# Sparse attention of a prompt and of eight samples as one block of eight rounds

## The chip, the cores and the metric

The kernel runs on one core of a Trainium2 chip. The metric is the device time of one execution in microseconds; the median of three runs is quoted. One more execution was recorded by the hardware profiler, and all rows below are from it.

## The reference

A decoder trunk of two layers for a prompt of 256 tokens and for 8 sampled sequences of 8 new tokens each, with 1024 past tokens in pages of 128. The second (odd) layer mixes tokens by sparse attention with 16 query heads in 4 groups of 4, each group with one key/value head of 64. Each query sees three branches, and their results are mixed by gates:

```python
    s_c = einsum('bqhgd,bnhd->bhgqn', q, kc) * scale + bias_2d(dist_c)      # compressed blocks
    p_c = masked_softmax(s_c, dist_c >= 0)
    o_c = einsum('bhgqn,bnhd->bqhgd', p_c, vc)
    imp = einsum('bhgqn,nj->bhqj', p_c, cover)                              # importance of selected blocks
    _, idx = lax.top_k(score, min(SLC_TOPN, n_sel))
    kg, vg = ks_t[bi, hi, idx], vs_t[bi, hi, idx]                           # the chosen blocks
    p_s = masked_softmax(einsum('bqhgd,bhqkd->bhgqk', q, kg) * scale + b_s, ...)
    o_s = einsum('bhgqk,bhqkd->bqhgd', p_s, vg)
    p_w = masked_softmax(einsum('bqhgd,bkhd->bhgqk', q, kw) * scale + bias_2d(dist_w), ...)   # window of 512
    o_w = einsum('bhgqk,bkhd->bqhgd', p_w, vw)
    return g[..., 0:1] * o_c + g[..., 1:2] * o_s + g[..., 2:3] * o_w
```

The prompt group has no past: 256 tokens, two query tiles of 128. For a sample the keys are 1024 past rows from its 8 pages, a window buffer of 512 and 8 new rows. Among the outputs are the window buffers of the samples, moved on by 8 rows (`o_wink`, `o_winv`).

## The kernel before

The odd layer runs as a series of blocks, one after the other: `project_stage` (the projections), `qk_norms` (norms of queries and keys, compression of the prompt's keys, gates), `sparse_prompt`, `sparse_sample`, `out_stage` (output projection), then the feed-forward. In a block each engine has its own instruction list, and semaphores order them: an engine waits until a semaphore has reached a count. SyncE (SP) and GpSimd (POOL) issue DMAs; each has a queue of its own. Weights of all stages come through `ring`, four slots of 2 MB that SyncE refills when `low_done` says that a slot has been read.

`sparse_prompt` works through 8 batches (t, v): t is the query tile, v the key/value head, and the 4 heads of its group go together. TensorE's order is `scores(n+1)` (L2482 and the compressed L2484, into PSUM banks 0 to 4), `turn(n)` (transposes of the weights, L2501, banks 5 and 6 in turn) and `values(n)` (L2517, L2520, bank 7). VectorE adds the bias from the table B1 (L2577), takes the maximum (L2583) and scales the exponentials by gate over sum (L2599); ScalarE takes the exponentials (L2537) and copies the transposes out of PSUM (L2550). SyncE issues, in this order, the 32 loads of B1 from `bias_rows` (L2463), the first sample's keys KS0 and window keys KW0 (L1826, L1829), and two copies from memory to memory for `o_wink` and `o_winv`. Nothing follows them in this block.

`sparse_sample` works through the 8 samples, with TensorE's order `scores(b+1)` and `values(b)`. `scores` multiplies the queries QB (built by ScalarE, L2820) by the compressed keys (L2752), by the pages KS and the window KW in column tiles of 32 (L2762) and by the new keys (L2764, L2768), and waits for VectorE's compressed weights for the importance (L2773). VectorE adds biases (L2896, L2897), drops the least important block (L2902 to L2912) and takes maxima (L2913, L2914); ScalarE takes exponentials (L2831, L2832). `values` transposes (L2787), lets ScalarE copy out (L2841), and multiplies by the values VS, VW and VN (L2800); then L2804 turns the result for OT. KS and KW have two buffers each, VS one. SyncE's list sets the order of the loads:

```python
load(sp, 1, "keys", (page_in[1], 1))
load(sp, 0, "first values", (first_values_in, 0))
with sp.Fori(1, NB // 2) as g:
    for i in range(2):
        load(sp, 2 * g + i, "keys", (page_in[i], i), (logit_ready.sem, logit_ready.at(i - 1) + 2 * g))
        load(sp, 2 * g + (i - 1), "first values", (first_values_in, 0),
             (out_ready.sem, out_ready.at(i - 1) + 2 * g))
```

The keys of a sample wait for the scores two samples before, the values for the values matmuls of the sample before. GpSimd first builds `same_q` and `block_no`, then loads the second half of the values, VW and VN in the same manner. In `qk_norms` SyncE loads weights of the compression (w1p and others), stores rows, writes the gates to memory (`gate_rows`) and gathers them as GS in 16 transfers.

Of the kernel before, what the change touches and what calls it, by code (L numbers as in the profile page):

```python
# [23 lines left out]
P = 128  # L24
# [135 lines left out]
def build(nc, io):  # L160
    ctx = ExitStack()
    with ctx:
# [603 lines left out]
        def out_stage(layer, n0, OT):  # L766
# [3 lines left out]
            with ExitStack() as stage:  # L770
# [91 lines left out]
        def project_stage(layer, n00, kinds, tail_w, tail_cols, tail_dst, tail_rows, early, ada_from, n_ada):  # L862
# [5 lines left out]
            with ExitStack() as stage:  # L868
# [11 lines left out]
                def _(sp):  # L880
# [7 lines left out]
                    for j in range(n):  # L888
                        if n0 + j + RING < NSLOT:
                            sp.wait_ge(low_done.sem, low_done.at(2 * j + 2))  # L890
                            fetch(sp, n0, 0, j)
# [893 lines left out]
        def odd_stage(n0):  # L1785
            with ExitStack() as whole:
                OT = sb("OT1", [P, KT, NT], F32, whole)
                n1 = odd_heads(n0, OT)
                return out_stage(1, n1, OT)

        def odd_heads(n0, OT):
            with ExitStack() as stage:
                def tile(name, shape):
# [19 lines left out]
                          for h in range(16)]  # L1813
                n1 = project_stage(1, n0, [(True, Q2[:, 0:4, :]), (True, Q2[:, 4:8, :]), (True, kcvc[:]),
                                           (True, kskw[:]), (False, vsvw)], w_gt, 48, GT, True, early,
                                   ADA_EVEN + 12 + ADA_LATE[0], ADA_LATE[1])
                Bw = tile("Bw", [P, WIN + LS])
                qk_norms(Q2, kskw, kcvc, vsvw, GT, GS, Bs, Bw, qkg, OT, KC, VC)

                KS = [tile("KS0", [P, NPG, 2, P])]  # L1820
                KW = [tile("KW0", [P, 2, WIN])]

                def load_first_keys(sp):
                    for p in range(NPG):
                        page = sp.value_load(pages[0:1, p:p + 1], min_val=0, max_val=NPOOL - 1)
                        sp.dma_start(KS[0][:, p, :, :].rearrange("p a n -> p (a n)"),  # L1826
                                     io["slc_kT"][bass.ds(page, 1), :, :].rearrange("a p n -> p (a n)"))\
                            .then_inc(page_in[0].sem, 16)
                    sp.dma_start(KW[0][:].rearrange("p t n -> p (t n)"),  # L1829
                                 io["win_kT"][0:1, :, :].rearrange("a p n -> p (a n)")).then_inc(page_in[0].sem, 16)  # L1830
                sparse_prompt(Q2, kskw, vsvw, GT, KC, VC, OT, load_first_keys)
                sparse_sample(Q2, kskw, vsvw, GS, Bs, Bw, KC, VC, OT, KS, KW, pages)
                return n1

# [392 lines left out]
        def qk_norms(Q2, kskw, kcvc, vsvw, GT, GS, Bs, Bw, qkg, OT, KC, VC):  # L2227


            with ExitStack() as stage:  # L2230
# [17 lines left out]
                def _(sp):  # L2248
# [6 lines left out]
                    sp.dma_start(io["new_rows"][1], vsvw[0:64, 2, :]).then_inc(loads.sem, 16)  # L2255
                    sp.wait_ge(act_step.sem, act_step.at(1))
# [9 lines left out]
                    sp.wait_ge(loads.sem, loads.at(32 + 256))  # L2266

# [146 lines left out]
            loads.close(32 + 256)  # L2414
            mlp_in.close(80)
# [14 lines left out]
        def sparse_prompt(Q2, kskw, vsvw, GT, KC, VC, OT, load_first_keys):  # L2430

            BATCHES = [(t, v) for t in range(2) for v in range(4)]
            with ExitStack() as stage:
                def tile(name, shape):
                    return sb(name, shape, F32, stage)
                B1 = tile("B1", [P, 16, 256])
                zs = [tile(f"zs{i}", [P, 8, 256]) for i in range(2)]
                zc = [tile(f"zc{i}", [P, 4, 16]) for i in range(2)]  # L2440
                mx = tile("mx", [P, 2, 12])
                sm = tile("sm", [P, 2, 12])
                pT = H[:].rearrange("p k n -> p (k n)").rearrange("p (s g q) -> p s g q", s=5, g=4)
                block = stage.enter_context(nc.Block(no_gpsimd_drain=True))

                def shape(t):
                    return P * (t + 1), 7 if t == 0 else 15

                def rounds(t):

                    out = [(2 * br + kt, 4 * br, kt * P) for br in range(2) for kt in range(t + 1)]
                    return out + [(4, None, 0)]
                first_round = []
                for t, v in BATCHES:
                    first_round.append(sum(len(rounds(t2)) for t2, _ in BATCHES[:len(first_round)]))

                @block.sync
                def _(sp):

                    f = io["bias_rows"].tensor  # L2460
                    for h, n, sig in ((0, 4, loads), (4, 12, table_in)):
                        for a in range(16):
                            sp.dma_start(B1[8 * a:8 * a + 8, h:h + n, :],  # L2463
                                         bass.AP(f, 8 * h * NDIST + DIST_HI - 128 - 8 * a,
                                                 [[NDIST - 1, 8], [8 * NDIST, n], [1, 256]])).then_inc(sig.sem, 16)
# [651 lines left out]
```

## Time and profile before

| | us |
|---|---|
| median of 3 runs (lowest, highest) | 1971.27 (1965.73, 1981.54) |
| profiled execution, its own time | 1977.11 |
| its span, first to last instruction | 1975.5 |
| `sparse_prompt` (1404.2 to 1551.5) | 147.3 |
| `sparse_sample` (1551.5 to 1693.7) | 142.2 |
| TensorE busy in the whole span | 1739.8 (88%) |
| VectorE, ScalarE, GpSimd busy | 839.8, 696.1, 120.1 |

Times in the rows are in us from the span's start unless marked ns. PE is TensorE's matmuls, PEld its weight loads, DVE VectorE, ACT ScalarE, SPq the DMA issues of SyncE. A granted clock of 1.0 is 2.4 GHz, of 0.5 it is 1.2 GHz. The two blocks that the change concerns are 15% of the span.

### The profile page before, as it was taken

Reading aid. Unit: us, or ns where it says so; the run is one execution under the profiler, and the core shown is the slowest. Engines: PE = TensorE matmul, PEld = TensorE weight load, DVE = VectorE, ACT = ScalarE, POOL = GpSimd, SP = SyncE. Lnnn points to the kernel's source line nnn. Section 1 sums busy time; section 2 is a strip of 40 time slices with the busy share of each in tenths; the row PEclk is TensorE's granted clock in tenths of the full one; section 3 lists DMA queues with packets and bytes.
Section 4 is the critical chain, followed back from the end, with each engine's and each line's share of the span. In section 5 each row is a group of like instructions: output and inputs, shape, how many; then the busy total and the mean of one; then the engine's idle time right before and its main releaser. Section 6 shows DMA issues by size and latency. Waiting matters only on the chain. (4 is left out here: it accounts for less than half of the span.)

```text
span 1975.5 us, 34686 instructions
## 1 busy us (share of the span) xinstructions
PE 1739.8 (88%) x14084; PEld 1572.5 (80%) x14084; DVE 839.8 (43%) x1111; ACT 696.1 (35%) x1039; POOL 120.1 (6%) x249
## 2 busy tenths in 40 slices
PE   6999999999645679999999999998689577899998
PEld 4779999989523468999989999897567344799998
DVE  3464443452432355343354444531135256454433
ACT  4353333243322124332343333434234233343332
POOL 3310000000133000000000000000000122000000
PEclk9999999999867569999999999998558688899999
DMA  9956665453479016666344343553340355343430
GB/s 321 392 191 278 256 260 202 171 215 129 157 258 340 25 67 234 261 260 261 133 186 185 142 157 142 180 197 130 59 183 1 97 177 177 118 171 133 166 128 28
DMA packets 71563, 354.10 MB, mean 179 GB/s; under 512 B 12194, under 2 KB 35634, under 8 KB 55123
## 3 DMA queue, kind: packets, MB, share of 16 engines
q1 hardware_dynamic: 59794, 317.60, 43.3%
q0 software_dynamic: 11648, 34.81, 5.3%
q8 instruction: 86, 1.41, 0.3%
q14 instruction: 35, 0.28, 0.0%
HBM read 344.69 MB, written 15.94 MB: 183 GB/s over the span
## 5 line engine op out<-in xcount | busy, mean ns | idle before, releaser
L457 DVE TENSOR_TENSOR sb_Wlow<-sb_ring,sb_Whigh 128x2048 fp32r<-128x2048 f32 x136 | 311.8, 2292 | 280.4 <-ACT sb_Whigh L454 280.4
L454 ACT ACTIVATE sb_Whigh<-sb_ring 128x2048 fp32r<-128x2048 f32 x136 | 260.1, 1912 | 161.0 <-PE PS L580 158.6
L580 PE MATMUL PS<-sb_Hhigh,sb_Whigh 128*128 128x320 f32 x1360 | 231.6, 313 | 0.5 <-DVE sb_Wlow L457 0.5
L580 PE MATMUL PS<-sb_Hlow,sb_Whigh 128*128 128x320 f32 x1360 | 228.0, 310 | 0.0
L580 PE MATMUL PS<-sb_Hhigh,sb_Wlow 128*128 128x320 f32 x1360 | 227.1, 309 | 0.0
L580 PEld LDWEIGHTS PS<-sb_Hhigh,sb_Whigh 128*128 128x128 f32 x1360 | 207.3, 189 | 4.8 <-issue 3.8
L580 PEld LDWEIGHTS PS<-sb_Hlow,sb_Whigh 128*128 128x128 f32 x1360 | 207.7, 189 | 0.0
L580 PEld LDWEIGHTS PS<-sb_Hhigh,sb_Wlow 128*128 128x128 f32 x1360 | 206.4, 188 | 0.0
L677 ACT ACTIVATE sb_S<-PS 128x320 f32<-128x320 f32 x88 | 38.5, 438 | 439.6 <-PE PS L580 428.2
L731 DVE TENSOR_TENSOR sb_S<-sb_S,PS 128x320 f32<-128x320 f32 x88 | 42.9, 488 | 268.1 <-ACT sb_S L677 268.1
L580 PE MATMUL PS<-sb_Ghigh,sb_Whigh 128*128 128x320 f32 x704 | 118.9, 309 | 0.0
L580 PE MATMUL PS<-sb_Ghigh,sb_Wlow 128*128 128x320 f32 x704 | 118.8, 309 | 0.0
L580 PE MATMUL PS<-sb_Glow,sb_Whigh 128*128 128x320 f32 x704 | 118.8, 309 | 0.0
L580 PEld LDWEIGHTS PS<-sb_Glow,sb_Whigh 128*128 128x128 f32 x704 | 107.2, 188 | 0.0
L580 PEld LDWEIGHTS PS<-sb_Ghigh,sb_Whigh 128*128 128x128 f32 x704 | 107.2, 188 | 0.0
L580 PEld LDWEIGHTS PS<-sb_Ghigh,sb_Wlow 128*128 128x128 f32 x704 | 107.2, 188 | 0.0
L457 DVE TENSOR_TENSOR sb_PWlow<-sb_ring,sb_PWhigh 128x2048 fp32r<-128x2048 f32 x22 | 50.4, 2291 | 86.0 <-ACT sb_PWhigh L454 86.0
L289 PE MATMUL PS<-sb_ring,sb_silu_c 128*32 128x128 f32 x2304 | 72.7, 280 | 3.5 <-PEq L529 1.4
L289 PEld LDWEIGHTS PS<-sb_ring,sb_silu_c 128*32 128x32 f32 x2304 | 62.9, 112 | 12.6 <-issue 12.1
L454 ACT ACTIVATE sb_PWhigh<-sb_ring 128x2048 fp32r<-128x2048 f32 x22 | 42.1, 1915 | 80.3 <-PE PS L911 80.3
L2129 DVE TENSOR_TENSOR sb_Clow<-sb_C,sb_Chigh 128x1024 fp32r<-128x1024 f32 x32 | 39.0, 1224 | 59.6 <-ACT sb_Chigh L2057 59.5
L2482 PE MATMUL PS<-sb_kskw,sb_Q 64*128 64x128 f32 (+1 forms) x128 | 44.4, 493 | 13.5 <-DVE sb_zc L2579 8.0
(446 smaller groups left out, 2357.3 us busy)
## 6 DMA issues: line engine op xcount, KB each, us to landing
sb_ring<-w_slots SPq DMA_DIRECT2D x119, 2048.0 KB, 7.7
sb_s_K<-sb_kT SPq DMA_DIRECT2D x32, 256.0 KB, 6.3
sb_s_K<-sb_kT POOLq DMA_DIRECT2D x32, 256.0 KB, 5.7
sb_s_V<-sb_v SPq DMA_DIRECT2D x32, 256.0 KB
sb_s_V<-sb_v POOLq DMA_DIRECT2D x32, 256.0 KB, 5.5
sb_KS<-slc_kT SPq DMA_DIRECT2D x64, 128.0 KB, 2.2
sb_C<-cmp_k SPq DMA_DIRECT2D x32, 128.0 KB, 7.5
sb_C<-cmp_k POOLq DMA_DIRECT2D x32, 128.0 KB, 6.2
```

Source lines behind the costliest of these rows:

```text
L289: mm = nc.tensor.matmul(PS[32 * m:32 * m + 32, bank, 0:P], silu_c32[:, k, :], ring[:, r, k, m * P:(m + 1) * P], start=(k == 0), stop=(k == ...
L454: nc.scalar.activation(Ws[0][:, b], columns, ACT.Copy).then_inc(high_done.sem, 1)
L457: nc.vector.tensor_tensor(Ws[1][:, b], columns, Ws[0][:, b], ALU.subtract).then_inc(low_done.sem, 1)
L580: mm = nc.tensor.matmul(to, Ws[w][:, b, q % KT, i, :], ins[x][:, q, :], start=(first and a == 0 and q == tiles[0]), stop=(last and a == 2 ...
L677: nc.scalar.activation(S[:, p % 2, :], PS[:, 2 * (p % 2), 0:NT], ACT.Silu)\
L731: nc.vector.tensor_tensor(S[:, p % 2, :], S[:, p % 2, :], PS[:, 2 * (p % 2) + 1, 0:NT], ALU.mult)\
L2129: nc.vector.tensor_tensor(part_of(Cs[1], q), columns(q), part_of(Cs[0], q), ALU.subtract)\
L2482: nc.tensor.matmul(PS[:, 2 * br + g // 2, (g % 2) * 256:(g % 2) * 256 + nk], q, kskw[r, 2 * br + v // 2, 0:nk], start=True, stop=True)
```

## The change

`sparse_prompt` and `sparse_sample` become one block, `sparse_both`, of rounds n = -1 to 7; a round takes sample n+1 (scores) and sample n (values) beside prompt batch n+1 and batch n. A prompt batch is now (t, vp, gp): two key/value heads on the two halves of the rows by two of their query heads. PSUM is split: banks 0 to 3 belong to the samples, 4 to 7 to the prompt. Additions of a bias with a maximum after it become one `tensor_tensor_reduce`. Sample scores use column tiles of 64. VectorE makes a part of the samples' PSUM copies, and the copy of the compressed values (L2838) is gone. The loops are unrolled. KS and KW have one buffer. B1 and the prompt's scores `zs_p` lie in two slots of the weight ring, so `project_stage` leaves two refills out and `out_stage` issues them first. B1 and the first sample's keys are loaded in `qk_norms`, on SyncE's queue between the write of `new_rows` and that of `gate_rows`. The window copies go into the new block behind the first values.

```diff
-        def out_stage(layer, n0, OT):
+        def out_stage(layer, n0, OT, held=0):
...
                 def _(sp):
+                    for j in range(held):
+                        fetch(sp, n0 - held, 0, j)
...
+                def load_first(sp):
+                    for a in range(16):
+                        sp.dma_start(B1[8 * a:8 * a + 8, :, :],
+                                     bass.AP(f, DIST_HI - 128 - 8 * a, [[NDIST - 1, 8], [8 * NDIST, 16], [1, 256]]))\
+                            .then_inc(table_in.sem, 16)
+                    load_keys(sp, KS, KW, pages, 0)
+                qk_norms(Q2, kskw, kcvc, vsvw, GT, GS, Bs, Bw, qkg, OT, KC, VC, load_first)
+                sparse_both(Q2, kskw, vsvw, GT, GS, Bs, Bw, KC, VC, OT, KS, KW, VS, pages, B1, zs_p)
...
+        def load_keys(eng, KS, KW, pages, b, used=None):
+            for p in range(NPG):
+                page = eng.value_load(pages[0:1, b * NPG + p:b * NPG + p + 1], min_val=0, max_val=NPOOL - 1)
+                if p == 0 and used is not None:
+                    eng.wait_ge(*used)
+                eng.dma_start(KS[:, p, :, :].rearrange("p a n -> p (a n)"),
+                              io["slc_kT"][bass.ds(page, 1), :, :].rearrange("a p n -> p (a n)")).then_inc(page_in[0].sem, 16)
+            eng.dma_start(KW[:].rearrange("p t n -> p (t n)"), io["win_kT"][b:b + 1, :, :].rearrange("a p n -> p (a n)"))\
+                .then_inc(page_in[0].sem, 16)
...
                     sp.dma_start(io["new_rows"][1], vsvw[0:64, 2, :]).then_inc(loads.sem, 16)
+                    load_first(sp)
                     sp.wait_ge(act_step.sem, act_step.at(1))
...
+                    for b in range(NB):
+                        if b:
+                            load_keys(sp, KS, KW, pages, b, (s_keys.sem, s_keys.at(b)))
+                        load_values(sp, b, range(HALF), first_values_in, (s_out.sem, s_out.at(b)) if b else None)
+                        if b == 0:
+                            store(sp, io["o_wink"], io["win_k"][:, LS:WIN, :])
+                            store(sp, io["o_winv"], io["win_v"][:, LS:WIN, :])
...
+                        for bank, keys in ((0, KS[:, 0:4]), (1, KS[:, 4:8]), (2, None)):
+                            for t in range(2):
+                                r = slice(64 * t, 64 * t + 64)
+                                nc.tensor.matmul(PS[r, bank, :], QB[:, t, r], KW[:, t, :] if keys is None else
+                                                 keys[:, :, t, :], start=True, stop=True)
...
+                    for n in range(-1, N):
+                        nxt = n + 1
+                        if nxt < N:
+                            sample_scores(nxt)
+                            prompt_scores(nxt, 0)
+                            sample_importance(nxt)
+                        if n >= 0:
+                            sample_turns(n)
+                            prompt_turns(n)
+                            sample_values(n)
+                        if nxt < N:
+                            prompt_scores(nxt, 1)
+                        if n >= 0:
+                            prompt_values(n)
+                            sample_back(n)
...
+                    def biased(b):
+                        i, st = b % 2, stats[b % 2]
+                        dve.wait_ge(s_keys.sem, s_keys.at(b + 1))
+                        nc.vector.tensor_tensor_reduce(out=zw[i][:, WIN:NW], in0=zwn, in1=Bw[:, WIN:NW], scale=1.0,
+                                                       scalar=NEG, op0=ALU.add, op1=ALU.max, accum_out=st[:, 5:6])
+                        nc.vector.tensor_tensor_reduce(out=zw[i][:, 0:WIN], in0=zwp, in1=Bw[:, 0:WIN], scale=1.0,
+                                                       scalar=NEG, op0=ALU.add, op1=ALU.max, accum_out=st[:, 4:5])
+                        nc.vector.tensor_tensor_reduce(out=zs[i][:, PAST:NS], in0=zsn, in1=Bs[:, PAST:NS], scale=1.0,
+                                                       scalar=NEG, op0=ALU.add, op1=ALU.max, accum_out=st[:, 8:9])
+                        nc.vector.tensor_tensor(zs[i][:, 0:PAST], zsp, Bs[:, 0:PAST], ALU.add).then_inc(s_evac.sem, 1)
...
+                    for n in range(-1, N):
+                        nxt = n + 1
+                        if nxt < N:
+                            compressed_max(nxt)
+                            prompt_max(nxt, 0)
+                            compressed_weights(nxt)
+                            biased(nxt)
+                        if n >= 0:
+                            sample_copies(n)
+                        if nxt < N:
+                            chosen_max(nxt)
+                            prompt_max(nxt, 1)
+                        if n >= 0:
+                            prompt_outs(n)
+                            sample_outs(n)
+                        if nxt < N:
+                            sample_weights(nxt)
+                            prompt_weights(nxt)
```

`sample_scores` begins with waits for its keys (`page_in`) and for QB; `sample_importance(b)` waits for `s_pc` (compressed weights) and `s_evac` (the last addition of `biased`); `s_keys` is signalled by the last score matmul and `s_out` by the last values matmul of a sample. `load_values` loads pages of VS as before. In `prompt_max(n, br)` there are four `tensor_tensor_reduce` of 128 or 256 columns for a branch, and for br = 0 four of 7 or 15 columns. ScalarE's order in a round is `compressed_exp`, `prompt_exps(.,0)`, `sample_copies`, `prompt_copies`, `queries`, `sample_exps`, `prompt_exps(.,1)`.

## Rows read from the trace of the kernel before

**Rows 1.** Span and mean granted clock of the core.
```profile
core 0: 1975.5 us, clock 0.904
```

**Rows 2.** Windows: us, busy of the five engines (count), PEclk, DMA share, GB/s.
```profile
1404.20:1551.50 147.30, 122.22 (x576) 94.04 (x576) 56.62 (x96) 56.41 (x224) 0.00 (x0) 0.65 0.27 82
1551.50:1693.70 142.20, 93.57 (x1392) 53.62 (x1392) 72.03 (x176) 43.37 (x128) 32.69 (x60) 0.77 0.56 168
1445.00:1475.00 30.00, 28.65 (x107) 20.50 (x106) 10.11 (x24) 11.94 (x54) 0.00 (x0) 0.50 0.48 207
1475.00:1480.00 5.00, 5.00 (x19) 4.09 (x18) 1.90 (x1) 0.60 (x1) 0.00 (x0) 0.50 0.00 0
1500.00:1538.00 38.00, 32.38 (x216) 24.91 (x214) 20.77 (x32) 22.71 (x85) 0.00 (x0) 0.99 0.01 1
```

**Rows 3.** Waits in both blocks: us in total, times, longest.
```profile
DVE sb_zs L2577 <- DMA sb_B<-bias_rows: 21.1, 2, 13.2
```

**Rows 4.** Timeline of SyncE's issues, 1355 to 1440: start, us, instruction, count.
```profile
1358.02 0.33 SPq L2250 DMA_DIRECT2D sb_w1p<-cmp_w  x1
...
1363.82 0.64 SPq L2257 DMA_DIRECT2D gate_rows<-sb_GT  x1
1372.59 5.54 SPq L2262 DMA_DIRECT2D sb_GS<-gate_rows  x16
...
1404.23 13.53 SPq L2463 DMA_DIRECT2D sb_B<-bias_rows  x32
1418.90 8.18 SPq L1826 DMA_DIRECT2D sb_KS<-slc_kT  x8
```

**Rows 5.** DMA issues, 1355 to 1440: count, KB each, median us to landing.
```profile
o_wink<-win_k SPq DMA_DIRECT2D x1, 4032.0 KB
...
sb_w1p<-cmp_w SPq DMA_DIRECT2D x1, 2048.0 KB, 8.1
...
sb_b1p<-cmp_b SPq DMA_DIRECT2D x1, 1.0 KB, 7.7
```

**Rows 6.** Timeline of TensorE's matmuls in the sample block.
```profile
1598.59 1.10 PE L2800 MATMUL PS<-sb_VS,sb_pT 128*32 128x64 f32 x64 [1.04 <-ACT sb_pT L2846]
...
1600.43 0.32 PE L2800 MATMUL PS<-sb_H,sb_pT 63*32 63x64 f32 x8
...
1604.83 1.11 PE L2752 MATMUL PS<-sb_KC,sb_QB 128*128 x4 [2.91 <-DMA sb_KW<-win_kT]
```

**Rows 7.** Timeline of SyncE's issues in the sample block.
```profile
1601.16 3.83 SPq L2681 DMA_DIRECT2D sb_VS<-slc_v  x4
1606.31 8.59 SPq L2681 DMA_DIRECT2D sb_KS<-slc_kT  x8
1615.08 0.33 SPq L2686 DMA_DIRECT2D sb_KW<-win_kT  x1
```

**Rows 8.** DMA issues, 1570 to 1640.
```profile
sb_KW<-win_kT SPq DMA_DIRECT2D x4, 512.0 KB, 3.3
```

**Rows 9.** Timeline of a round's scores on TensorE: first scores, importance.
```profile
1572.90 1.11 PE L2752 MATMUL PS<-sb_KC,sb_QB 128*128 x4 [8.61 <-ACT sb_QB L2820]
...
1580.14 0.41 PE L2773 MATMUL PS<-sb_H 128*128 128x63 f32 x2
```

**Rows 10.** Groups by line and form, both blocks: count, busy us, mean ns, idle before.
```profile
L2501 PE MATMUL PS<-sb_ident,sb_zs 128*128 128x128 f32 x96 | 20.0, 379 | 10.5 <-DVE sb_zc L2600 9.8 <-ACT sb_H L2550 0.6
L2482 PE MATMUL PS<-sb_kskw,sb_Q 64*128 64x128 f32 x64 | 19.2, 453 | 13.5 <-DVE sb_zc L2579 8.0 <-PEq L2230 5.4
...
L2537 ACT ACTIVATE sb_zs<-sb_zs,sb_mx 128x256 f32<-128x256 f32 x32 | 15.8, 494 | 4.8 <-DVE sb_mx L2586 4.8
...
L2599 DVE TENSOR_TENSOR sb_zs<-sb_zs,sb_sm 128x2048 f32<-128x2048 f32 x4 | 9.2, 2292 | 0.1
...
L2577 DVE TENSOR_TENSOR sb_zs<-PS,sb_B 128x1024 f32<-128x1024 f32 x4 | 4.9, 1220 | 25.6 <-DMA sb_B<-bias_rows 21.1 <-PE PS L2484 4.5
```

**Rows 11.** Timeline of GpSimd at the start of the sample block.
```profile
1552.56 3.68 POOL L2709 TENSOR_SCALAR_AFFINE_SELECT sb_H<-sb_H 128x128 f32<-128x128 f32 x9
```

More of the change, by code:

```diff
@@ L1815, in odd_heads @@
                                            (True, kskw[:]), (False, vsvw)], w_gt, 48, GT, True, early,
-                                   ADA_EVEN + 12 + ADA_LATE[0], ADA_LATE[1])
+                                   ADA_EVEN + 12 + ADA_LATE[0], ADA_LATE[1], 2)
                 Bw = tile("Bw", [P, WIN + LS])
[L1818 to L1830, printed above, removed]
@@ L2453, in sparse_prompt @@
[L2453 to L2465, printed above, removed]
-                    load_first_keys(sp)
-                    store(sp, io["o_wink"], io["win_k"][:, LS:WIN, :])
-                    store(sp, io["o_winv"], io["win_v"][:, LS:WIN, :])
@@ L2666, in sparse_sample, with shape @@
+                zsn = PS[:, SMALL, 128:128 + LS]
+                zwn = PS[:, SMALL, 136:136 + LS]
+                out_p = PS[:, SMALL, 192:256]
+                back_p = PS[:, SMALL, 256:256 + P]
                 block = stage.enter_context(nc.Block(no_gpsimd_drain=True))
                 BUILT = 12
-                def load(eng, b, what, sig, used=None):
-                    i = sig[1]
-                    src = io["slc_kT"] if what == "keys" else io["slc_v"]
-                    span = {"keys": range(NPG), "first values": range(HALF), "values": range(HALF, NPG)}[what]
+                def shape(n):
+                    t = BATCHES[n][0]
+                    return P * (t + 1), 7 if t == 0 else 15
@@ new lines, in rounds, with heads, load_values @@
+                def rounds(n):
+                    out = [(2 * br + kt, 4 * br, kt * P) for br in range(2) for kt in range(BATCHES[n][0] + 1)]
+                    return out + [(4, None, 0)]
+                first_round = [sum(len(rounds(m)) for m in range(n)) for n in range(N + 1)]
+                def heads(n):
+                    t, vp, gp = BATCHES[n]
+                    return [(vv, gg, 2 * vp + vv, 2 * gp + gg) for vv in range(2) for gg in range(2)]
+                def load_values(eng, b, span, sig, used=None):
@@ L2693, in _ @@
                 @block.sync
                 def _(sp):
-                    load(sp, 1, "keys", (page_in[1], 1))
-                    load(sp, 0, "first values", (first_values_in, 0))
-                    with sp.Fori(1, NB // 2) as g:
-                        for i in range(2):
-                            load(sp, 2 * g + i, "keys", (page_in[i], i), (logit_ready.sem, logit_ready.at(i - 1) + 2 * g))
-                            load(sp, 2 * g + (i - 1), "first values", (first_values_in, 0),
-                                 (out_ready.sem, out_ready.at(i - 1) + 2 * g))
@@ L2849, in first @@
[L2849 to L2859 removed]
+                            .then_inc(s_exp.sem, 1)
```

708 lines of the change are left out of this document (348 added, 360 removed).

## The prediction, before the change was run

> **What bounds the kernel now.** I first read the spans [rows 1]: the profiled execution has a span of 1975.5 us inside a run of 1977.11 us, 5.8 us above the median of 1971.27, so a step worth less than 6 us is inside what one run differs from another. Then the windows by stage [rows 2]: the prompt block takes 147.3 us with TensorE busy 122.2, the sample block 142.2 us with TensorE busy 93.6. Together they are 289.5 us, and TensorE is idle in 73.7 of them. The granted clock is 0.65 and 0.77, so much of the work runs at 1.2 GHz and less at 2.4. VectorE is busy 128.7 us in the two, ScalarE 99.8. No engine fills its time, which is the room the change can work with.
>
> Then the waits. In the prompt block VectorE waits 21.1 us for the bias table B1 [rows 3]. SyncE's timeline [rows 4] shows why: the 32 bias transfers are issued only when the block begins (1404.23). Behind them on the same queue come the eight pages of KS0 (8.18 us of issuing), KW0, and the two window copies. The copies are 2 x 4032 KB [rows 5], 8.26 MB; at the 207 GB/s of the windows of [rows 2] that is 39.9 us, and the last window there, with DMA share 0.00, shows that they ended at 1475. So they began near 1436, behind everything queued earlier, and used a share of 0.48, that is 8 of the 16 engines. They hinder nobody now, since nothing is queued after them before 1551.5.
>
> In the sample block the chain to look at is the one through SyncE's queue. The values of one sample end at 1600.43 + 0.32 = 1600.75 [rows 6]. SyncE waited for that to overwrite VS: it then issues four value pages (1601.16), eight key pages (1606.31) and KW (1615.08) [rows 7], and a KW issue lands after 3.3 us [rows 8]. Sum from values' end to keys landed: 1615.08 + 3.3 - 1600.75 = 17.6 us. TensorE's L2752 at 1604.83 waited 2.91 us for KW [rows 6], so this chain is already just as long as the round of about 16 us that it has to fit into. It fits because the keys that follow values(b) there are those of sample b+2.
>
> **The change, part by part.** The sum is made for the block that replaces the 289.5 us.
>
> Interleaving two kinds of rounds takes idle time from TensorE. If keys were always there, I walk one round in the written order as about 25 us (its parts stand below), the block as 225 to 235 us with start and tail.
>
> But keys are single-buffered now, and SyncE's order is keys(b), values(b), keys(b+1). keys(b+1) therefore wait behind values(b), which wait for the values matmuls of sample b-1. TensorE wants keys(b+1) right after those, with only prompt_scores(.,1), prompt_values and sample_back in between, 4 to 6 us. I write a period as C + D.
>
> **C**, values' end to keys landed: the measured 17.6, or 16.5 without the 1.3 us between the two groups of issues; I take 17.0. The work on TensorE inside it costs nothing, and neither do the weights of VectorE and the exponentials of ScalarE that belong to the round after.
>
> **D**, from sample_scores(b+1) to the end of sample_values(b), is a chain in TensorE's program order:
> - sample_scores: 1572.90 to 1580.14 is 7.2 us [rows 9], mostly at the low clock; column tiles of 64 in place of 32 halve the instructions, each group of column tiles already ran together, so I book no gain.
> - prompt_scores(.,0): L2482 is 19.2 us/64 = 0.30 each at 128 columns [rows 10]; with the compressed ones 1.0 us for t = 0 and 1.5 for t = 1.
> - VectorE until s_evac. The trace has no tensor_tensor_reduce. From tensor_tensor (1024 elements 1220 ns, 2048 2292 ns, [rows 10]) one costs 0.15 us + 1.05 ns an element: 128 columns 0.28, 256 0.42, 512 0.68. The lower bound is this for each; the upper is twice it, an add and then a reduce. prompt_max(.,0) is then four large, four small and two negations, 2.4 us (t = 0) or 2.9; compressed_weights 0.8; biased 0.16 + 0.68 + 0.16 + 1.22 (its largest is of L2577's size) = 2.2; steps between them 0.4. That is 5.8 and 6.3, twice-priced 8.6 and 9.6. I take 6.4 and 6.9, near the lower end, since the row of a one-pass instruction of the same two operands is the nearest.
> - sample_importance 0.5.
> - turns: L2501 is 20.0/96 = 0.208 each [rows 10], 15 + 12 of them 5.6 us (t = 0), 15 + 20 of them 7.3 (t = 1). VectorE takes some copies off ScalarE, which I book at nothing: the other copies hide it.
> - sample_values: 1598.59 to 1600.75 is 2.2 us in a faster stretch [rows 6]; 2.7 taken.
>
> D is 23.4 for t = 0 and 26.1 for t = 1, periods 40.4 and 43.1. With TensorE at 2.4 GHz throughout, its share of D (17.0 and 19.2) would be some 10.9 and 12.3, so D 17.3 and 19.2. I take the low clock: TensorE now stands still for about 12 us in each period, and the sample block, which stands still less, has 0.77 [rows 2].
>
> **The window copies** are the second cost. They are moved behind values(0) and in front of keys(1), on the same queue. They start about 7.5 us into the block and last 39.9 at 8 engines, so to 47; keys(1) lie behind them on those engines. That a queue serves in order is seen in [rows 5]: a transfer of 1 KB issued just behind the 2048 KB of w1p landed 7.7 us after its issue, w1p 8.1. keys(1) are then there at 47 + 3.3 = 50 at best; at the pace of B1 and the first keys (3.5 MB in 1436 - 1404 = 32 us), 47 + 14 = 61. I take 53, nearer the row of the same load. Without the copies it is 3.7 for the set-up on GpSimd [rows 11] with its 1.3 of other steps, 7.2 of scores, 8.6 + 0.3 of issue and 3.3 to land, 25. So the copies cost 28 us, once.
>
> The Trainium skill, "DMA: Bandwidth & Descriptors", sections "Queues, rings and completion order" and "Why a DMA increments its semaphore by 16 and not by 1", says that each engine takes a queue's descriptors in the order of its ring, and that a copy runs on the largest number of engines up to 16 that divides its slowest dimension, 8 for these copies. Both agree with the 0.48 and speak against this order of issues. Were the copies spread over 16 engines, the sum would be 20 us less.
>
> **Block**: 53 (to scores(1)) + 3 x 40.4 + 41.8 (the mixed round) + 2 x 43.1 + 26.1 (scores(7) to values(6)) + 25 for the tail = 353. The tail is prompt_max(7,1) 2, four exponentials (0.49 each by L2537 [rows 10], with the reads of the accumulator about 2.7), weights 3.3 (2.29 of it L2599), turns 7.3, values, prompt values and back about 8, waits 1.7. Against 289.5: +64. The 21.1 us wait for B1 is gone inside this.
>
> **qk_norms.** B1 (16 transfers), KS and KW now stand on SyncE's queue ahead of gate_rows and of the 16 GS gathers. gate_rows was issued at 1363.82 and GS at 1372.59 for 5.54 us [rows 4], with 26 us to spare before 1404.23. Now gate_rows follows 15 us of issuing and, on the rings, 3.5 MB, which took 32 us: from w1p's end (1358.02 + 8.1 [rows 4, 5]) to 1398, landed near 1400, GS issued to 1406, landed 1408 or 1409. The stage then ends about 5 us later; if B1 is slower in the company of the stage's own transfers, 16; if faster, 0. I take +5.
>
> **out_stage.** Two refills are issued one stage later. Each is of w1p's size, 8 us [rows 5], and is for the stage behind it, while the two slots out_stage itself reads are in the ring: 0, and up to 8 if that cover were gone. The copy L2838 and the loops' overhead: below 1 us each, 0.
>
> Sum: +64 + 5 = +69. On the profiled run that is 1977 + 69 = 2046; on the median 2040.
>
> **The rivals.**
> - *Engines bound* (the other side): keys(b+1) arrive before TensorE has done with prompt_scores(.,1), prompt_values and sample_back. It decides at the point where C is hidden: the block is below 284 us when the mean period is below (284 - 25 - 26 - 25)/6 = 35 with keys(1) unhindered, and at its full size 225 to 235, 1911 to 1922 us. For it: only 3.3 of the 17.6 us of C is transfer, and prompt work could grow into it. Against: the values wait stands ahead of the key issues in every sample.
> - *Full clock*: the interleaved work keeps TensorE at 2.4 GHz, periods 34.3 and 36.2. Block 53 + 102.9 + 35.3 + 72.4 + 19.2 + 20 = 303, +18 with qk_norms, 1989. For it: [rows 2] have 0.99 in a stretch of 38 us of prompt work. Against: the wait C in each period.
> - *Copies don't delay* keys(1): 28 us less, 2012. With the full clock as well, 1961. Against: the order of the queue.
> - *VectorE is the bound inside D*: tensor_tensor_reduce at twice the price adds 2.2 and 2.7 us to each of seven D, plus the same in prompt_max(.,1), up to 25 us: 2065.
>
> **How the numbers follow.** Chances: the forecast 0.57 (own range 2015 to 2066 from C 16.5 to 17.6, D 20 to 26, keys(1) at 50 to 61, qk_norms 0 to 16), copies that don't delay 0.11, VectorE 0.12, full clock 0.12 (half of it with the copies' delay), engines bound 0.08. One per cent, 20 us, is about what a measurement here can tell from no change. Within 1% lie 1952 to 1991: the two full-clock cases, 0.12 less a little for those that come out beyond 1991. Faster by more: the engine-bound case, 0.09 with the edge. Slower: 0.80. The range reaches down through half of the full-clock cases and up through most of VectorE's: 1983 to 2075; the engine-bound case and the rest of the full-clock one stay out.
>
> **What would show it.** Right: L2752's successor, the first matmul of sample_scores, waits for a DMA of KW in nearly every round, 10 us or more each; SyncE's value issues start at the end of sample_values; the DMA share is 0.48 from about 7 to 47 us into the block, with TensorE idle at its end; no wait of VectorE for B1; GS's issue about 30 us later. Wrong: rounds of about 25 us without a DMA wait, or keys(1) landing at 25; a granted clock near 1.0; tensor_tensor_reduce rows at twice those of tensor_tensor.

## The result and the profile after

The changed kernel takes 2025.55 us (median of 4 runs, 2011.42 to 2031.69) against 1973.14 us of the kernel before, run beside it. The ratio is 1.024, its 95% interval 1.0197 to 1.0282: slower by 2.4%, with the lower end of the interval just under 2%. The forecast was 2040 in a range of 1983 to 2075.

| us, profiled executions | before | after | forecast of the difference |
|---|---|---|---|
| span | 1975.5 | 2030.1 | |
| start of `qk_norms` (first issue of w1p) | 1358.0 | 1361.9 | 0 |
| `qk_norms` | 46.2 | 60.3 | +5 |
| sparse attention | 289.5 | 325.1 | +64 |
| the rest | | | 0 |

The 54.6 us between the spans are 3.9 ahead of `qk_norms`, 14.1 in it, 35.6 in the block and about 1 behind it. Ahead of `qk_norms` the kernels of this study differ only in the two weight refills that `project_stage` leaves out, and the end of that part lies between 1348 and 1362 us in the profiled executions, without a pattern by kernel; so the 3.9 us are read as scatter, stages are compared by their own length, and whole kernels by medians. A stage scatters too: `qk_norms` in the code of the changed kernel takes 60.3, 60.3, 61.2, 56.0 and 61.7 us in the five traces that have it.

The windows of the changed kernel by stage and by round (columns as in [rows 2]):
```profile
1361.90:1422.20 60.30, 30.27 (x146) 24.52 (x146) 8.02 (x14) 27.45 (x30) 1.40 (x6) 0.64 0.67 133
1422.20:1747.30 325.10, 164.63 (x1872) 112.82 (x1872) 122.81 (x536) 90.39 (x320) 30.48 (x57) 0.67 0.31 99
1422.20:1474.00 51.80, 10.35 (x50) 5.70 (x50) 11.86 (x60) 7.99 (x38) 5.99 (x15) 0.53 0.60 221
...
1511.70:1550.30 38.60, 19.66 (x223) 13.12 (x223) 14.16 (x67) 10.28 (x39) 3.45 (x6) 0.63 0.27 83
...
1667.00:1705.50 38.50, 20.98 (x248) 15.22 (x246) 16.55 (x67) 12.34 (x41) 3.51 (x6) 0.72 0.28 84
...
1429.00:1469.00 40.00, 7.87 (x44) 4.24 (x40) 11.39 (x58) 6.86 (x32) 2.35 (x4) 0.54 0.61 232
1500.00:1510.00 10.00, 0.00 (x0) 0.00 (x0) 2.88 (x9) 0.00 (x0) 1.03 (x2) 0.56 0.65 200
```

The merge does save engine time: TensorE is busy 164.6 us where the two blocks had 215.8 [rows 2], and VectorE 122.8 where they had 128.7. But the block is longer by 35.6 us, so TensorE now stands idle for 160.5 us of it, up from 73.7. The last row shows such an idle time: ten microseconds in which no TensorE instruction runs and DMAs move 200 GB/s.

The waits in the block name what TensorE idles for:
```profile
PE PS L2593 <- DMA sb_KW<-win_kT: 107.9, 7, 33.6
```

The first of these seven, 33.6 us, is the wait behind the window copies; the other six are 12.4 us on the mean. SyncE's timeline says why, as [rows 7] did for the kernel before:
```profile
1425.92 0.86 SPq L1045 DMA_DIRECT2D o_wink<-win_k  x1
1426.84 0.70 SPq L1045 DMA_DIRECT2D o_winv<-win_v  x1
1434.15 14.06 SPq L1842 DMA_DIRECT2D sb_KS<-slc_kT  x8
1448.26 19.20 SPq L1844 DMA_DIRECT2D sb_KW<-win_kT  x1
...
1532.65 4.05 SPq L2544 DMA_DIRECT2D sb_VS<-slc_v  x4
1537.46 8.32 SPq L1842 DMA_DIRECT2D sb_KS<-slc_kT  x8
1545.82 0.76 SPq L1844 DMA_DIRECT2D sb_KW<-win_kT  x1
```

One round on TensorE, from the first sample scores to the next ones:
```profile
1511.68 1.11 PE L2593 MATMUL PS<-sb_KC,sb_QB 128*128 128x63 f32 x4 [13.07 <-DMA sb_KW<-win_kT]
...
1519.15 0.72 PE L2664 MATMUL PS<-sb_kskw,sb_Q 64*128 64x128 f32 x8
1519.70 0.61 PE L2671 MATMUL PS<-sb_KC,sb_Q 64*128 64x7 f32 x8
1524.61 0.66 PE L2615 MATMUL PS<-sb_H 128*128 128x63 f32 x2 [4.29 <-DVE sb_H L2837]
...
1532.13 0.32 PE L2643 MATMUL PS<-sb_VC,sb_pT_s 63*32 63x64 f32 x8
...
1550.25 1.12 PE L2593 MATMUL PS<-sb_KC,sb_QB 128*128 128x63 f32 x4 [12.67 <-DMA sb_KW<-win_kT]
```

The values end at 1532.45, SyncE issues the value pages at 1532.65, then eight key pages, then KW, and TensorE starts again at 1550.25. So C, from the end of the values to the keys' landing, is 17.8 us, D, from the first scores to the end of the values, is 1532.45 - 1511.68 = 20.8, and the period is 38.6. The prompt's matmuls stand in the shadow of the wait, as does VectorE's and ScalarE's work of the round.

### The profile page after: what moved, and what is told of

It is laid out like the page before. It is cut to its first block and busy times, and to the rows that moved or that the text cites. A ratio compares the mean times of both kernels' runs of the same rounds, so it can differ in the third digit from the quotient of the medians.

```text
span 2030.1 us, 34238 instructions
## 1 busy us (share of the span) xinstructions
PE 1693.6 (83%) x13988; PEld 1540.9 (76%) x13988; DVE 833.8 (41%) x1375; ACT 686.6 (34%) x1007; POOL 118.5 (6%) x249
## 5 line engine op out<-in xcount | busy, mean ns | idle before, releaser
L2593 PE MATMUL PS<-sb_KC,sb_QB 128*128 128x63 f32 x32 | 8.9, 434 | 131.7 <-DMA sb_KW<-win_kT 107.9
L2593 PEld LDWEIGHTS PS<-sb_KC,sb_QB 128*128 128x128 f32 x32 | 7.4, 322 | 133.3 <-DMA sb_KW<-win_kT 109.4
```

The costliest lines, as they stand in the source:

```text
L2593: mm = nc.tensor.matmul(zcp, QB[:, t, :], KC[:, t, 64 * b:64 * b + NC], start=(t == 0), stop=(t == 1))
```

## The experiments

Each is timed beside the kernel before, and its ratio is to that kernel. None leaves out any part of the computation. Block lengths are from `sparse_both`'s first value issue to the first refill of the weight ring. Lines that are left out of an edit are marked by dots.

**Keys first (e1).** One edit in SyncE's list of the changed kernel:
```diff
-                    for b in range(NB):
-                        if b:
-                            load_keys(sp, KS, KW, pages, b, (s_keys.sem, s_keys.at(b)))
-                        load_values(sp, b, range(HALF), first_values_in, (s_out.sem, s_out.at(b)) if b else None)
...
+                    load_values(sp, 0, range(HALF), first_values_in)
+                    store(sp, io["o_wink"], io["win_k"][:, LS:WIN, :])
+                    store(sp, io["o_winv"], io["win_v"][:, LS:WIN, :])
+                    load_keys(sp, KS, KW, pages, 1, (s_keys.sem, s_keys.at(1)))
+                    for b in range(1, NB):
+                        if b + 1 < NB:
+                            load_keys(sp, KS, KW, pages, b + 1, (s_keys.sem, s_keys.at(b + 1)))
+                        load_values(sp, b, range(HALF), first_values_in, (s_out.sem, s_out.at(b)))
```


> One edit on the changed kernel: SyncE issues the keys of sample b+1 ahead of the values of sample b; the single buffer and its waits stay. Theory (the chain through SyncE's queue sets the period): keys(b+1) are issued from the end of scores(b), 7.5 us into D, and land some 12 us later, before sample_values(b-1) ends at 20.8. The wait for KW before L2593 goes in six rounds, the period falls from 38.6 to some 26 us, 75 us less: 1950. Rival 1 (TensorE at its low clock and the engines set the period): less than 15 us gained. Rival 2 (the values become the last to arrive, since they are issued later): a wait of sample_values for VS takes the place, about 35 us gained, 1990.

Measured: 1951.97 us, ratio to the kernel before 0.9887 (0.9814 to 0.9961); the block is 250.4 us, 74.8 less than in the changed kernel. Of the waits for KW one is left, the one behind the window copies:
```profile
PE PS L2594 <- DMA sb_KW<-win_kT: 34.5, 1, 34.5
PE PS L2594 <- DVE sb_OT L2891: 4.0, 6, 0.7
```
In the other six rounds TensorE starts its scores 0.7 us after VectorE's last copy of the sample before. The keys are issued from the end of the scores on (1503.50), the values after the values matmuls (1517.28):
```profile
1503.50 7.95 SPq L1842 DMA_DIRECT2D sb_KS<-slc_kT  x8
1511.49 0.43 SPq L1844 DMA_DIRECT2D sb_KW<-win_kT  x1
1517.28 4.05 SPq L2544 DMA_DIRECT2D sb_VS<-slc_v  x4
1527.45 7.95 SPq L1842 DMA_DIRECT2D sb_KS<-slc_kT  x8
```
The period is 1527.45 - 1503.50 = 24.0 us here and up to 28.7 in the late rounds. Neither rival came: the gain is 75 us and not 15, and no wait of TensorE for VS appears. One exchange in the queue takes away twice what the merge had added to the block, so the order in the queue is shown to be the main cause, with one buffer for the keys in both kernels.

**Values first in the kernel before (b1).** The reverse edit, on the two-block kernel with its two key buffers: in SyncE's loop the two `load` calls change places.
```diff
                         for i in range(2):
-                            load(sp, 2 * g + i, "keys", (page_in[i], i), (logit_ready.sem, logit_ready.at(i - 1) + 2 * g))
                             load(sp, 2 * g + (i - 1), "first values", (first_values_in, 0),
                                  (out_ready.sem, out_ready.at(i - 1) + 2 * g))
+                            load(sp, 2 * g + i, "keys", (page_in[i], i), (logit_ready.sem, logit_ready.at(i - 1) + 2 * g))
```


> On the kernel before, with its two blocks and its two key buffers: in SyncE's loop values(b) are issued ahead of keys(b+1). Theory (the order in the queue alone makes the chain C + D, whatever the number of buffers): six rounds of the sample block grow from 16.1 to 17.6 + 11.6 = 29 us, 78 us more than the kernel before: 2051. Rival (the single buffer is what exposes the loads): no change, since two buffers are still there.

Measured: 2065.82 us, ratio 1.0465 (1.0411 to 1.0519). The value issues of successive samples, 1632.90 and 1662.68 among them, are 28.7 to 30.2 us apart, and TensorE waits for KW in six rounds:
```profile
1632.39 0.32 PE L2800 MATMUL PS<-sb_H,sb_pT 63*32 63x64 f32 x8
1650.09 1.11 PE L2752 MATMUL PS<-sb_KC,sb_QB 128*128 x4 [16.21 <-DMA sb_KW<-win_kT]
```
C is 17.4 us there, close to the changed kernel's. The profiled execution is the fastest of this kernel's five (2049.47); the median is 15 us above the expectation, and no trace shows where those 15 lie. Two buffers do not help when the issue itself stands behind a wait, and the rival of the single buffer falls. A `sparse_both` with two buffers was not tried.

**Copies in parts (e2).** Each window copy is cut by sample, each part again into 16 pieces, and the pair of sample b is issued behind the keys of sample b:
```diff
+                    def window_copy(b):
+                        for dst, src in (("o_wink", "win_k"), ("o_winv", "win_v")):
+                            store(sp, bass.AP(io[dst].tensor, b * (WIN - LS) * 256, [[(WIN - LS) * 16, 16], [1, (WIN - LS) * 16]]),
+                                  bass.AP(io[src].tensor, b * WIN * 256 + LS * 256, [[(WIN - LS) * 16, 16], [1, (WIN - LS) * 16]]))
...
                             load_keys(sp, KS, KW, pages, b, (s_keys.sem, s_keys.at(b)))
+                            window_copy(b)
...
                         if b == 0:
-                            store(sp, io["o_wink"], io["win_k"][:, LS:WIN, :])
-                            store(sp, io["o_winv"], io["win_v"][:, LS:WIN, :])
+                            window_copy(b)
```


> One edit on the changed kernel: each of the two window copies is cut into eight (one sample each, on all 16 engines), and a pair is issued behind the keys of each sample, in place of all ahead of keys(1). Theory (the copies hold keys(1) back, once): scores(1) start 28 us earlier, nothing else changes: 1998. Rival (8 MB have to be moved anyway, so the time only moves into the rounds): each round 2 to 4 us longer, gain 0 to 14 us, 2012 to 2026.

Measured: 1988.99 us, ratio 1.0088 (1.0044 to 1.0133). The block is 293.5 us, 31.6 less; scores(1) start 23.9 us into the block (1433.28), where they started at 52.5 (first line e2, second the changed kernel):
```profile
1433.28 1.11 PE L2597 MATMUL PS<-sb_KC,sb_QB 128*128 128x63 f32 x4 [5.47 <-DMA sb_KW<-win_kT]
```
```profile
1474.73 1.12 PE L2593 MATMUL PS<-sb_KC,sb_QB 128*128 128x63 f32 x4 [33.57 <-DMA sb_KW<-win_kT]
```
The time does not come back in the rounds: their value issues are 38.1 us apart on the mean, against 38.6 in the changed kernel.

**Copies on 16 engines (e8).** The copies stay whole and in their place; only their slowest dimension is now 16 pieces of each sample's rows in place of the 8 samples.
```diff
-                            store(sp, io["o_wink"], io["win_k"][:, LS:WIN, :])
+                            store(sp, bass.AP(io["o_wink"].tensor, 0, [[(WIN - LS) * 16, 16], [(WIN - LS) * 256, NB], [1, (WIN - LS) * 16]]),
+                                  bass.AP(io["win_k"].tensor, LS * 256, [[(WIN - LS) * 16, 16], [WIN * 256, NB], [1, (WIN - LS) * 16]]))
...
```


> One edit on the changed kernel: each window copy, still whole and in its place, has 16 pieces as its slowest dimension in place of the 8 samples. Theory (the copies' 39 us come from running on 8 engines): they take about 20 us, scores(1) start 18 to 20 us earlier: 2007. Rival (the memory sets the copies' pace, 207 GB/s): no change, 2026.

Measured: 2005.64 us, ratio 1.0164 (1.011 to 1.0219), the block 308.1 us, 17.0 less. The window shows nearly all engines at work, where the changed kernel has 0.61 and 232 GB/s in the window from 1429 above. The second fence is the start of scores(1):
```profile
1420.00:1440.00 20.00, 7.62 (x46) 4.36 (x42) 11.39 (x58) 7.04 (x34) 2.41 (x5) 0.59 0.99 325
```
```profile
1453.25 1.11 PE L2595 MATMUL PS<-sb_KC,sb_QB 128*128 128x63 f32 x4 [21.34 <-DMA sb_KW<-win_kT]
```
Scores(1) start 39.6 us into the block (block start 1413.66), 12.9 earlier than in the changed kernel and not the 18 to 20 expected; the other 4 us of the block's gain lie in the rounds, which the theory does not speak of. So the median on the expectation is in part luck, and of the 28.6 us that e2 takes from the wait about 13 are due to the engines that the copies left unused, the rest to their place. The Trainium skill's rule on that dimension, "DMA: Bandwidth & Descriptors", section "Why a DMA increments its semaphore by 16 and not by 1", is borne out by the shares, 0.61 with 8 pieces and 0.99 with 16; keys and values are moved in both windows too.

**Gates first (e3).** In `qk_norms` the write of gate_rows and the gathers of GS go first, then the first keys, then B1; VectorE waits for B1 at the start of the next block.
```diff
                 def load_first(sp):
+                    load_keys(sp, KS, KW, pages, 0)
                     for a in range(16):
...
-                    load_keys(sp, KS, KW, pages, 0)
...
-                    load_first(sp)
                     sp.wait_ge(act_step.sem, act_step.at(1))
...
+                    load_first(sp)
                     sp.wait_ge(centred.sem, centred.at(1))
...
-                    sp.wait_ge(table_in.sem, table_in.at(256))
...
                     dve.wait_ge(pool_step.sem, pool_step.at(BUILT))
+                    dve.wait_ge(table_in.sem, table_in.at(256))
```


> One edit on the changed kernel: in qk_norms SyncE writes gate_rows and gathers GS first, then loads the first keys, then B1; the wait for B1 moves from the end of qk_norms to VectorE's start in the block that follows. Theory (B1 and the keys ahead of GS hold the end of qk_norms back): qk_norms ends 14 us earlier, B1 is there by the time VectorE needs it: 2012. Rival (the 22 us in which the sixteen B1 loads are issued are a price of their own, which now falls into the next block): VectorE waits for B1 up to 14 us, no gain.

Measured: 2025.16 us, ratio 1.0267 (1.0191 to 1.0343): no gain, as the rival had it. `qk_norms` is 52.7 us, 7.6 less, and the block 334.4, 9.3 more:
```profile
DVE sb_H L2813 <- DMA sb_ring<-bias_rows: 23.0, 1, 23.0
```
My reason, the place of gate_rows and GS, was only half of it: B1's load is itself long, and moving it moves the wait. Its 2 MB are in 16 transfers whose slowest dimension is 8 partitions. In the changed kernel they took 22.27 us to issue (first fence, SyncE's timeline), and in a window in which almost only they are moved the engines are at share 0.59 and 74 GB/s (second fence):
```profile
1367.19 22.27 SPq L1829 DMA_DIRECT2D sb_ring<-bias_rows  x16
...
1400.39 1.14 SPq L1844 DMA_DIRECT2D sb_KW<-win_kT  x1
1401.58 1.17 SPq L2270 DMA_DIRECT2D gate_rows<-sb_GT  x1
1413.94 5.54 SPq L2275 DMA_DIRECT2D sb_GS<-gate_rows  x16
```
```profile
1373.60:1390.00 16.40, 11.43 (x76) 10.84 (x77) 4.57 (x7) 9.42 (x13) 0.00 (x0) 0.54 0.59 74
```

**B1 by GpSimd (f1).** On the changed kernel, B1's 16 transfers go to GpSimd's queue at the start of `qk_norms`, and VectorE waits for them where it first reads B1. The keys stay ahead of gate_rows.
```diff
-                def load_first(sp):
+                def load_bias(pool):
                     for a in range(16):
-                        sp.dma_start(B1[8 * a:8 * a + 8, :, :],
+                        pool.dma_start(B1[8 * a:8 * a + 8, :, :],
                                      bass.AP(f, DIST_HI - 128 - 8 * a, [[NDIST - 1, 8], [8 * NDIST, 16], [1, 256]]))\
-                            .then_inc(table_in.sem, 16)
-                    load_keys(sp, KS, KW, pages, 0)
+                            .then_inc(bias_in.sem, 16)
...
                     pool_step.count = step.n
+                    load_bias(pool)
...
+                        if n == 0 and br == 0:
+                            dve.wait_ge(bias_in.sem, bias_in.at(256))
```


> One edit on the changed kernel: B1 is issued by GpSimd on its own queue at the start of qk_norms, and VectorE waits for it in front of prompt_max(0,0); the first keys stay ahead of gate_rows on SyncE's queue. Theory (the sixteen B1 loads, with 22.3 us of issuing and half of the engines, are the part of load_first that holds gate_rows and GS back; the keys alone, 9 to 10 us of issuing, fit into the 26 us that were to spare): qk_norms falls from 60.3 to 47, the block after it stays at 325: 2012. Rival (what counts are the 3.5 MB ahead of gate_rows, by whichever queue): qk_norms stays above 55, 2020 or more.

Measured: 2016.02 us, ratio 1.0208 (1.0145 to 1.0272). `qk_norms` is 47.7 us, 12.6 less, and the block 321.1, so nothing came back. The medians differ by 9.5 us, and the interval overlaps that of the changed kernel, so the reading rests on the stage, whose scatter in the traces of the same code is 56.0 to 61.7. GpSimd issues the 16 in 9.55 us (first fence), SyncE reaches gate_rows 23 us into the stage in place of 40 (second fence), and in a window in which B1 is moved all DMA engines are busy (100 GB/s, third fence; the share adds up the time of packets and passes 1 here, at 1.10):
```profile
1363.13 9.55 POOL L1829 DMA_DIRECT2D sb_ring<-bias_rows  x16 [0.30 <-POOL sb_sel L2284]
```
```profile
1385.31 0.52 SPq L2269 DMA_DIRECT2D gate_rows<-sb_GT  x1
1396.10 5.55 SPq L2274 DMA_DIRECT2D sb_GS<-gate_rows  x16
```
```profile
1372.60:1377.00 4.40, 1.71 (x18) 1.71 (x22) 2.18 (x4) 3.80 (x3) 0.09 (x1) 0.79 1.10 100
```
The edit does three things at once: B1 starts 4 us earlier in the stage, SyncE's list is rid of its 22 us of issuing, and the load runs on all engines. Which of them the 12.6 us are due to was not separated; a B1 load on all engines from SyncE's queue was not tried.

**Add, then maximum (e7).** Each tensor_tensor_reduce becomes a tensor_tensor and a tensor_reduce, with a wait between them; the lower limit that the fused form started from moves into the negation behind it.
```diff
+                    def add_max(out, in0, in1, accum_out):
+                        step(nc.vector.tensor_tensor(out, in0, in1, ALU.add))
+                        return nc.vector.tensor_reduce(accum_out, out, AX.XY if len(out.ap) == 3 else AX.X, ALU.max)
...
-                            last = nc.vector.tensor_scalar(part, part, -1.0, None, ALU.mult)
+                            last = nc.vector.tensor_scalar(part, part, NEG / 10, -1.0, ALU.max, ALU.mult)
```


> One part of the change undone: each tensor_tensor_reduce becomes a tensor_tensor and a tensor_reduce. Theory (D is a chain, and what VectorE does ahead of s_evac stands in it): 2.4 to 3.0 us more in prompt_max(.,0) and 1.3 in biased, seven times, and about 3 in the tail, 30 us more than the changed kernel: 2055. Rival (the wait for the keys absorbs it, as it absorbs everything else on VectorE): within 10 us of the changed kernel, 2026 to 2036.

Measured: 2040.41 us, ratio 1.0344 (1.0289 to 1.04), 15 us above the changed kernel by medians; the block is 347.2 us, 22.0 longer, 3 us a round. The profiled `qk_norms` happens to be 4.3 us shorter in the same code, which is a part of the difference between 22 and 15. The theory was right in kind (it stands in the chain D; the rival's waits absorb only what lies in C) but too large: 30 us against 22 in the block and 15 between the medians. In the changed kernel the fused form costs what one addition costs (first fence); in e7 the addition and the maximum cost that each (second fence):
```profile
1596.05 0.42 DVE L2902 CUSTOM_DVE_ANT_0 sb_ring<-PS,sb_ring 128x256 f32<-128x256 f32 x1 [7.32 <-PE PS L2671]
1596.39 0.08 DVE L2902 DVE_READ_ACCUMULATOR2_ANT sb_mx<- 128x1 f32 x1
```
```profile
L2812 DVE TENSOR_REDUCE sb_mx<-sb_ring 128x1 f32<-128x256 f32 x32 | 13.4, 420 | 1.1
L2811 DVE TENSOR_TENSOR sb_ring<-PS,sb_ring 128x256 f32<-128x256 f32 x32 | 13.3, 417 | 31.8 <-PE PS L2671 25.8 <-PE PS L2664 6.0
```

**The edits together (e4, e5).** e4 is keys first, copies in parts (the pair of sample b - 1 behind the values of sample b) and gates first. e5 is e4 with B1 by GpSimd.

> The three edits together: keys(b+1) ahead of values(b), the copies in parts behind the values, gates first. Theory (three separate causes that add): 75 + 28 + 14 = 117 us less than the changed kernel, 1909, 3.2% below the kernel before. Rival (what is taken from one shows up in another, a common limit such as VectorE's or TensorE's own chain near 30 us a round): 1940 to 1960.

> The kernel with all three edits, and B1 issued by GpSimd on its own queue at the start of qk_norms; VectorE waits for it in front of prompt_max(0,0). Theory (B1's own load, 20 us on half of the engines, is what holds qk_norms' end and the first round back, wherever it stands in SyncE's queue): qk_norms falls from 50.6 to the 46 of its own work, the first round starts without VectorE's 20.4 us wait for B1, together 11 us less than 1918: 1907. Rival (GpSimd's queue uses the same engines beside w1p, so the load ends no earlier and w1p later): no gain or 5 us lost.

Measured: e4 1918.22 us, ratio 0.9716 (0.9643 to 0.9788); e5 1908.26 us, ratio 0.9669 (0.9619 to 0.9719), faster than both kernels. Each median is within 10 us of its expectation. For e4 that is the sum and not each part: 75, 28 and 14 us were booked, and by the single traces the edits gave 74.8 in the block (e1), 31.6 in the block (e2) and a loss of 1.6 in stage and block together (e3). Their sum, about 105, is what e4's trace has (50.6 and 230.2 us, about 105 less than the changed kernel), so the three do add; it is the 14 for the gates that was not there. The windows of e5, `qk_norms` and the block:
```profile
1352.10:1399.40 47.30, 31.69 (x146) 25.35 (x146) 8.01 (x14) 27.45 (x30) 10.67 (x20) 0.64 0.70 168
1399.40:1620.80 221.40, 159.10 (x1872) 113.92 (x1872) 122.64 (x536) 91.09 (x320) 30.82 (x58) 0.77 0.47 146
```
With its loads in time the merged block takes 221.4 us against 289.5 of the two, with the granted clock up from 0.67 in the changed kernel to 0.77. Of the 289.5 us, 21.1 were the wait for B1 [rows 3], which is now loaded ahead of the block; two blocks with an early B1 were not tried, so the 68 us between the two are not the worth of the interleaving alone. No round but the first waits for KW (4.4 us). The successive key issues are 23.9 us apart in the first rounds and up to 28.7 later. The longest regular wait on TensorE is now 4.29 to 4.9 us a round for VectorE's additions, ahead of the importance:
```profile
1458.17 0.66 PE L2619 MATMUL PS<-sb_H 128*128 128x63 f32 x2 [4.29 <-DVE sb_H L2841]
...
1470.73 1.01 PE L2597 MATMUL PS<-sb_KC,sb_QB 128*128 128x63 f32 x4 [0.66 <-DVE sb_OT L2894]
```

## Why the prediction was right, point by point

**What bounds it.** The argument was that the period becomes C + D because keys(b+1) are issued behind values(b). The wait of L2593 for KW in all seven rounds after the first, and the two orders tried in both kernels (e1, b1), show it. C was sized 17.0 and measured 17.8 in the round above and 16.5 in a late one (1686.75 to 1703.28):
```profile
1664.70 1.11 PE L2593 MATMUL PS<-sb_KC,sb_QB 128*128 128x63 f32 x4 [11.21 <-DMA sb_KW<-win_kT]
...
1677.26 0.66 PE L2615 MATMUL PS<-sb_H 128*128 128x63 f32 x2 [4.86 <-DVE sb_H L2837]
...
1686.43 0.32 PE L2643 MATMUL PS<-sb_VC,sb_pT_s 63*32 63x64 f32 x8
...
1703.28 1.12 PE L2593 MATMUL PS<-sb_KC,sb_QB 128*128 128x63 f32 x4 [11.64 <-DMA sb_KW<-win_kT]
```

**D** was oversized: 23.4 and 26.1 predicted, 20.8 and 22.1 measured. The terms, with t = 0 from the round above and t = 1 from the one that starts at 1664.70:

| term | predicted | measured |
|---|---|---|
| sample_scores | 7.2 | 7.5; 6.1 at t = 1 |
| prompt_scores(.,0) | 1.0; 1.5 | 1.2; 1.6 |
| VectorE to s_evac | 6.4; 6.9 | 4.3; 4.9 |
| importance | 0.5 | 0.5 |
| turns | 5.6; 7.3 | 5.2; 6.9 |
| sample_values | 2.7 | 2.2 |

The largest is VectorE's. I placed it above my lower bound, the price of one tensor_tensor each; the instruction cost just that, 0.42 us for 256 columns, and 0.08 for the read of the accumulator. My lower bound of 5.8 was itself above. One reason is in the rows of e7's section: the read starts 0.34 us after an instruction of 0.42, so the two overlap by 0.08. The rest of the difference was not broken down. In the late round TensorE also had more of its high clock (0.72 in the window of that round) than I allowed.

**The sum of the block.** 53 to scores(1): measured 1474.73 - 1422.22 = 52.5. Six periods of 41.5 on the mean: measured (1703.28 - 1474.73)/6 = 38.1, 20.6 us less in all. From scores(7) to the end 51.1: measured 1747.36 - 1703.28 = 44.1; the terms of the tail were not taken apart. Together 353 against 325: the forecast of +64 was +35.6.

**The copies** were sized at 28 us: with them cut up, scores(1) start 28.6 us earlier and the block is 31.6 shorter. The part of it that the prediction put down to the unused engines (20 us less on 16) was 12.9 in e8. Of the two rules named there the 0.48 bears only on the number of engines; the order of a queue rests on the two landings of [rows 5] and on e2. Beyond the forecast, SyncE itself was held: the KW issue behind the copies took 19.20 us, where it takes 0.43 with a free queue.

**qk_norms** was undersized: +5 predicted, with 16 as the upper bound, and +14.1 measured. The step that failed is the time for B1 and the first keys, 32 us from w1p's landing. In the changed kernel w1p landed at 1369.9 and KW, the last of them, at 1400.39 + 13.3 = 1413.7, which is 43.8 us:
```profile
sb_w1p<-cmp_w SPq DMA_DIRECT2D x1, 2048.0 KB, 8.0
...
sb_KW<-win_kT SPq DMA_DIRECT2D x1, 512.0 KB, 13.3
```
gate_rows stands behind them, and GS was issued at 1413.94. Some 4 of the 12 us too few are the stage's own stores, 1.4 MB, which stand between w1p and B1 and which the sum left out (the engines move 391 GB/s from 1369.9 to 1373.6); the rest is pace. e3 and f1 show that it is B1's load by SyncE that costs the time, and not the place of gate_rows as such; how much of that is half of the engines and how much the issuing stays open.

**Luck.** The block came 28 us shorter than its sum and `qk_norms` 9 us longer than booked. The two misses partly cancel, so the forecast of 2040 lies nearer to the 2025.55 than its parts do to theirs.

**The rivals.** Engines bound is what e1, e4 and e5 turn the kernel into: the block was walked at 225 to 235 and measures 230.2 in e4 and 221.4 in e5. It did not hold in the changed kernel, where the values stood ahead. The full clock did not come (0.67 in the block); it is higher where the waits are gone, 0.77 in e5, and not near 1. The copies do delay. Twice the price for tensor_tensor_reduce was refuted by its rows. Of the signs, two were off in size: the DMA share over the copies was 0.61, since GpSimd's values and the keys are moved in the same window, and GS was issued 37 us later in the stage, not 30. **out_stage** was right at about nothing: the rest of the span is 1 us longer.

## What to carry to other kernels

When two loops are merged, write down for each in-order queue which wait stands ahead of which load, and compare it with the order in which the consumer wants the data: here one exchange of two lines in the issue list was worth 75 us, and the whole change, with its loads in time, 68 in the block (289.5 - 221.4), of which up to 21 may be the early load of B1. A second buffer did not repair an issue that stood behind another buffer's wait (b1), and with a single one no round waited for keys once the issue came early, but for the first behind the copies (e1). Bulk copies that nobody waits for belong behind or between the loads that somebody waits for, and in a shape that uses all engines.

## What the runs showed of the hardware that was not expected

An issue can take long itself when much is under way ahead of it: SyncE took 22.27 us for 16 transfers of B1 (GpSimd 9.55 for the same 16 on its own queue), and for one KW 19.20 us behind the window copies as they were, 10.12 behind the same copies on 16 engines (e8), and 0.43 with the copies cut up (e2). So a slow transfer held up not only the transfers behind it but also the issues of everything later in that engine's list. What exactly the issue waits for, no run shows.

tensor_tensor_reduce shows up in the trace as a custom VectorE instruction followed by a read of the accumulator of 0.08 us, and costs 286, 421, 685 and 1226 ns at 128, 256, 512 and 1024 columns. In e7 the tensor_tensor at the same places costs 282, 417, 681 and 1226 ns, and the tensor_reduce behind it 286, 420, 686 and 1220. So the maximum came with the addition for the price of the read.
